# Sums of expert outputs kept in DRAM by adding DMAs, last block on TensorE, first experts reordered, row gather bounded

## The chip, the cores and the metric

One core of one Trainium2 chip runs one program. The metric is the device time of one execution in microseconds, and the median over runs is compared between the kernel before and the kernel changed.

## The reference

The program is one hybrid layer (banded attention, a gated linear recurrence and another gated one), followed by a second block (latent attention and a delta-rule recurrence), whose last part is a mixture of experts. The change lies in that last part and at its two ends. 512 tokens of 1024 elements, 32 experts, each token goes to 4 of them:

```python
def expert_block(args):
    idx, e = args                       # 128 slots of one expert
    u = clamped_swiglu(h_pad[idx] @ w1[e] + b1[e])
    return u @ w2[e] + b2[e]
y_slots = lax.map(expert_block, (slot_tok.reshape(n_blocks, EXPERT_BLOCK), block_expert))
y = jnp.zeros((t + 1, d), jnp.float32).at[slot_tok].add(
    y_slots.reshape(n_slots, d).astype(jnp.float32) * slot_gate[:, None])
...
x = layer_norm(DEEPNORM_ALPHA * x + (1.0 + gt2) * ffn, ln2_g[i], ln2_b[i])
```

So each token's result is the sum of four gated rows from four experts, scaled, added to alpha times the token's own row and normalised. 4 x 512 rows over 32 experts are 64 rows for an expert on average, in blocks of 128 slots; the other slots of a block are unused.

## The kernel before

The whole program is written out by hand, engine by engine, with semaphores; nothing is scheduled by a tool. `experts` (L3039) runs the 32 blocks. For each block, 12 weight chunks of 1 MB each (8 of the first layer, 4 of the second) are loaded by the SP queue into a ring of six places (`c.raw`, "expert_weights" in the trace). ScalarE rounds each chunk to a high part (`high`, L3560, into a ring of four), VectorE forms the low part (`low`, L3367), and TensorE multiplies with both (`chunks`, L3259).

One step `i` of the loop on TensorE is `first_layer(i)`, `turn_next_rows(i)` (it transposes `xg`, the gathered token rows of block i+1, L3247), `second_layer(i)` (the second layer of block i-1) and `turn_own_u(i)`. Steps 2 to 31 run in a hardware loop. A step of the loop on the other engines:

- VectorE: four `low`, `low_u`, three `low`, `linear`, one `low`, `product`, three `low`, `linear`, one `low`, `product`, `low_rows`. Its four first `low` are those of this step's chunks 0 to 3.
- ScalarE: four `high`, `put_y(i-2)`, which copies the finished output of block i-2 from PSUM (banks 6 and 7) to `ysb` (L3582) and sends it to a DRAM table `Y` with one row for each slot (L3584, "slot_outputs" in the trace); then `high_u`, and the other eight `high`.
- GpSimd: waits until `xg` is free, which is when `turn_next_rows(i-1)` has run, in the step before, and fetches the rows of block i+1 for `turn_next_rows(i)`. `fetch` (L3217 to L3222) first loads the 128 token numbers of the block ("block_tokens"), waits for them, and gathers 128 rows by them from `h_rows` ("h_mix<-h_rows"). A slot that is not used holds token 0, so its row is read too.

```python
def step(i):                          # GpSimd
    pool.wait_ge(turned_x.sem, 1 + i)
    fetch(i + 1)
```

In front of the loop, TensorE forms the rows of the first two experts with matmuls against one-hot matrices (`first_rows`, L3323), one after the other, and then runs `first_layer(0)`, `turn_own_u(0)` and step 1. Behind the loop, ScalarE puts out the last two blocks; GpSimd gathers 16 times 128 rows of `Y` (four for each token, L3236), and for each of four tiles of 128 tokens ScalarE, VectorE and TensorE form the gated sum, add the second layer's bias by gates (L3357, L3358), scale, add the token's row, and normalise (`sum_rows` L3516 to L3529, `finish_rstd`, `gain`).

Of the kernel before, what the change touches and what calls it, by code (L numbers as in the profile page):

```python
# [14 lines left out]
ALU = mybir.AluOpType  # L15
# [93 lines left out]
class Core:  # L109


    def __init__(self, nc, ctx):
# [19 lines left out]
        self.stored = Signal(nc, "stored", 16)  # L132
# [4 lines left out]
        self.gathered = Signal(nc, "gathered", 16)  # L137
        self.final_loaded = Signal(nc, "final_loaded", 16)
        self.final_stored = Signal(nc, "final_stored", 16)
        self.bias_stored = Signal(nc, "bias_parts_stored", 16)  # L140
        self.extra = Signal(nc, "outputs_ready")
# [406 lines left out]
def mixers(c, A, mod, b1_parts, Y, y, vec, rows_in):  # L548
# [91 lines left out]
    with ExitStack() as ctx:  # L640
# [57 lines left out]
        with nc.Block("mixers") as block:  # L698

            @block.sync  # L700
            def _(sp):
# [30 lines left out]
                for n in range(RAWS, pieces):  # L732
# [5 lines left out]
                    if 20 <= n < 24:  # L738
                        k = n - 20
                        sp.dma_start(Y[E * CAP:SLOTS, k * 256:(k + 1) * 256].rearrange("(b s) n -> s b n", s=CAP),  # L740
                                     c.zeros[:].unsqueeze(1).broadcast_to([P, EXTRA, 256])).then_inc(c.zero_filled.sem, 16)
# [757 lines left out]
def joined(c, name, weights, h, vec, before, after, done_with):  # L1499
# [27 lines left out]
    x_in, rows_stored, router_in = [own(f"x_{t}_in", 16) for t in range(TT)], own("rows_stored", 16), own("router_in", 16)  # L1527
# [12 lines left out]
    with ExitStack() as ctx:  # L1540
# [11 lines left out]
        with nc.Block(name) as block:  # L1552
# [13 lines left out]
            def _(sp):  # L1566
# [168 lines left out]
            def _(dve):  # L1735
# [12 lines left out]
                def prepare_rows():  # L1748
# [6 lines left out]
                    c.dve(dve, v.tensor_tensor(A_row, A_row, gain, ALU.mult))  # L1755

# [52 lines left out]
                def keep_x(t):  # L1809
# [3 lines left out]
                    scaled(c.x, wide, t, slice(0, D), shift)  # L1813
# [26 lines left out]
def hybrid_then_moe(nc, A, out):  # L1840
    with ExitStack() as ctx:
        c = Core(nc, ctx)
        Y = nc.dram_tensor("slot_outputs", [SLOTS, D], F32).ap()
# [7 lines left out]
        with ExitStack() as entry:  # L1851
            vec = entry.enter_context(nc.sbuf_tensor("enter_rows", [P, 5, D], F32))
            rows_in = Signal(nc, "enter_rows_in", 16)
            done_with = mixers(c, A, mod, bias_rows, Y, h, vec, rows_in)
# [24 lines left out]
        gates_T = ctx.enter_context(nc.sbuf_tensor("gates_by_expert_T", [E, SEQ], F32))  # L1879
        bias2 = ctx.enter_context(nc.sbuf_tensor("bias_2", [E, D], F32))  # L1880
        gate_diag = ctx.enter_context(nc.sbuf_tensor("last_gate_diagonal", [P, TT, P], F32))
        rb = ctx.enter_context(nc.sbuf_tensor("router_b", [P, E], F32))
        h_rows, done_with = mixed(c, A, h, part, vec, bias2, rb)
# [1156 lines left out]

# [638 lines left out]
```

## Time and profile before

| what | value |
|---|---|
| median of 3 runs | 2189.36 us (2186.21 to 2190.55) |
| profiled execution, its own time | 2179.64 us |
| its span, first to last instruction | 2178.0 us |
| mean granted TensorE clock | 0.928 |
| TensorE busy | 1948.8 us (89%) |
| VectorE / ScalarE / GpSimd busy | 1630.3 / 1244.0 / 322.9 us |

PE is TensorE (PEld its weight loads), DVE VectorE, ACT ScalarE, POOL GpSimd; SPq, ACTq are the instructions that issue DMAs on SP and ScalarE. Times in rows are microseconds from the start of the span. Steps 2 to 31 of the loop lie between 1040 and 2090 us.

### The profile page before, as it was taken

To read this page: it belongs to the slowest core of one execution; us is meant where nothing else is said; L and a number is where in the kernel's file an instruction comes from. 1 tells how busy PE (TensorE), PEld (TensorE's weight loads), DVE (VectorE), ACT (ScalarE), POOL (GpSimd) and SP (SyncE) were. 2 spreads that over 40 slices of the span, in tenths; PEclk is the share of its full clock that TensorE was granted. 3 is DMA by queue.
4 is the path that set the end of the run, shared out by engine and by line. 5 is a ranking of instruction groups with operands and counts; after the bars stand their busy time and mean duration, and the time that the engine had idled before them with its cause. 6 is when DMAs were issued, how large, how long until landed. Compare 5 with 4: busy or idle time off the path is not lost.

```text
span 2178.0 us, 26817 instructions
## 1 busy us (share of the span) xinstructions
PE 1948.8 (89%) x9142; PEld 1544.9 (71%) x9142; DVE 1630.3 (75%) x1652; ACT 1244.0 (57%) x1255; POOL 322.9 (15%) x291
## 2 busy tenths in 40 slices
PE   7999888889853798888999999999999999999965
PEld 5766655666641687686888888888888888888851
DVE  5664344853568736777899999999899999999847
ACT  5545555323342132236777777777777777777731
POOL 3436431000000140032000000000000000000012
PEclk9999989989986688978999999999999999999985
DMA  7448423232000101359999999999999999999953
GB/s 207 150 154 271 143 92 122 75 93 58 15 11 0 30 20 47 143 166 323 394 394 389 386 393 382 400 382 400 381 396 388 387 397 381 399 381 400 385 183 128
DMA packets 189918, 536.09 MB, mean 246 GB/s; under 512 B 36146, under 2 KB 60290, under 8 KB 189858
## 3 DMA queue, kind: packets, MB, share of 16 engines
q1 hardware_dynamic: 165506, 461.66, 57.1%
q0 software_dynamic: 17664, 56.86, 7.6%
q10 hardware_dynamic: 6688, 16.79, 1.9%
q8 instruction: 35, 0.57, 0.1%
q14 instruction: 25, 0.20, 0.0%
HBM read 504.92 MB, written 30.33 MB: 246 GB/s over the span
## 4 chain that ended last, share of the span: by engine, by line
PE 52%; DVE 2%; DMA 1%; ACT 0%; issue 0%; POOL 0%; SPq 0%; ACTq 0%; POOLq 0%; DVEq 0%
PE banks L3259 48%; PE banks L3247 2%; PE banks L3323 1%; DMA bias_rows<-bias_parts 1%; PE banks L3253 0%; DVE expert_weights L3516 0%; DMA expert_weights<-slot_outputs,token_slots 0%; DVE x_tokens L3541 0%; DVE out_stats L3526 0%; DVE glu L3516 0%; PE banks L3357 0%; PE banks L3358 0%; ACT weights_hi L3560 0%; DVE expert_weights L3523 0%; DVE expert_weights L3521 0%
## 5 line engine op out<-in xcount | busy, mean ns | idle before, releaser
L3367 DVE TENSOR_TENSOR weights_lo<-expert_weights,weights_hi 128x2048 fp32r<-128x2048 f32 x384 | 878.8, 2290 | 94.6 <-ACT weights_hi L3560 93.7
L3560 ACT ACTIVATE weights_hi<-expert_weights 128x2048 fp32r<-128x2048 f32 x384 | 737.6, 1922 | 227.5 <-PE banks L3259 224.3
L3259 PE MATMUL banks<-weights_hi,rows_hi 128*128 128x512 f32 x1024 | 320.3, 394 | 0.0
L3259 PE MATMUL banks<-weights_hi,rows_lo 128*128 128x512 f32 x1024 | 317.2, 391 | 0.0
L3259 PE MATMUL banks<-weights_lo,rows_hi 128*128 128x512 f32 x1024 | 275.1, 391 | 0.0
L3259 PEld LDWEIGHTS banks<-weights_hi,rows_hi 128*128 128x128 f32 x1024 | 190.7, 189 | 45.5 <-issue 7.5
L3259 PEld LDWEIGHTS banks<-weights_lo,rows_hi 128*128 128x128 f32 x1024 | 192.9, 188 | 40.7
L3259 PEld LDWEIGHTS banks<-weights_hi,rows_lo 128*128 128x128 f32 x1024 | 192.8, 188 | 40.4
L3259 PE MATMUL banks<-weights_hi,u_hi 128*128 128x512 f32 x512 | 161.5, 397 | 3.7 <-ACT weights_hi L3560 3.7
L3259 PE MATMUL banks<-weights_hi,u_lo 128*128 128x512 f32 x512 | 158.8, 392 | 0.0
L3217 POOL DMA_DIRECT2D block_tokens<-slot_tokens x31 | 17.4, 562 | 823.5 <-PE banks L3247 817.2
L3259 PE MATMUL banks<-weights_lo,u_hi 128*128 128x512 f32 x512 | 137.5, 391 | 0.0
L862 PE MATMUL banks<-w_in_parts,hnT_parts 128*128 128x512 f32 (+1 forms) x480 | 126.3, 414 | 0.0
L3259 PEld LDWEIGHTS banks<-weights_hi,u_lo 128*128 128x128 f32 x512 | 96.7, 189 | 20.3
L3259 PEld LDWEIGHTS banks<-weights_lo,u_hi 128*128 128x128 f32 x512 | 96.5, 188 | 20.1
L3259 PEld LDWEIGHTS banks<-weights_hi,u_hi 128*128 128x128 f32 x512 | 94.1, 189 | 21.6 <-ACT weights_hi L3560 3.9
L862 PEld LDWEIGHTS banks<-w_in_parts,hnT_parts 128*128 128x128 f32 x480 | 93.7, 202 | 22.1 <-issue 7.3
L1211 DVE TENSOR_TENSOR w_in_parts<-w_in_landing,w_in_parts 128x1024 fp32r<-128x1024 f32 (+2 forms) x36 | 54.7, 1520 | 73.0 <-ACT w_in_parts L1042 72.9
L2014 PE MATMUL banks<-hT_parts,second_parts 128*128 128x512 f32 x336 | 90.7, 423 | 3.6 <-DVE rwkv_raw L2162 3.6
L862 PE MATMUL banks<-hnT_parts,w_in_parts 128*128 128x512 f32 x336 | 84.0, 403 | 3.8 <-DVE hnT_parts L1417 3.8
L2014 PEld LDWEIGHTS banks<-hT_parts,second_parts 128*128 128x128 f32 x336 | 64.2, 193 | 26.4 <-issue 7.2
L862 PEld LDWEIGHTS banks<-hnT_parts,w_in_parts 128*128 128x128 f32 x336 | 62.7, 191 | 25.9 <-issue 13.2
(567 smaller groups left out, 2800.4 us busy)
## 6 DMA issues: line engine op xcount, KB each, us to landing
expert_weights<-in_exp_w SPq DMA_DIRECT2D x384, 1024.0 KB, 8.4
enter_rows<-in_ada_w POOLq DMA_DIRECT2D x24, 1024.0 KB, 5.7
slot_outputs<-h_mix ACTq DMA_DIRECT2D x32, 512.0 KB, 7.4
slot_outputs<-zeros SPq DMA_DIRECT2D x4, 1920.0 KB, 10.0
w_in_landing<-in_w_in SPq DMA_DIRECT2D x16, 384.0 KB, 3.4
second_landing<-in_w_in SPq DMA_DIRECT2D x12, 512.0 KB, 3.6
x_tokens<-in_x SPq DMA_DIRECT2D x8, 512.0 KB, 6.8
w_in_landing<-in_w_in SPq DMA_DIRECT2D x8, 512.0 KB, 3.7
```

The costliest lines, as they stand in the source:

```text
L862: last = nc.tensor.matmul(out, left, right, start=(k == 0 and r == 1), stop=(k == DT - 1 and p == 1))
L1211: v.tensor_tensor(parts[:, n % PLACES, 1, :, 0:w], raw[:, n % RAWS, :, 0:w], parts[:, n % PLACES, 0, :, 0:w], ALU.subtract).then_inc(lo_re ...
L2014: last = nc.tensor.matmul(c.banks[:, b, :], parts[:, n % PLACES, s, kk, tile(b)], hT[:, r, k, :], start=(k == 0 and r == 1), stop=(k == DT ...
L3217: pool.dma_start(ids[:], slot_ids[bass.ds(i, 1), :, :].rearrange("b s o -> (b s) o"), allow_slow_non_contiguous=True).then_inc(ids_in.sem, 16)
L3247: last = nc.tensor.transpose(turned_bank[:, k, :], src[:, k * P:(k + 1) * P], c.ident[:])
L3259: last = nc.tensor.matmul(c.banks[:, bank + n, :], left[:, 2 * q + kk, :], right[:, q, kk * FF + n * 512:kk * FF + (n + 1) * 512], start=s ...
L3323: last = nc.tensor.matmul(bank[:, k, :], h[:, t, k * P:(k + 1) * P], own_slots[:, i, t, :], start=(t == 0), stop=(t == TT - 1))
L3367: nc.vector.tensor_tensor(w_lo[:, ch % SPLIT, :], c.raw[:, ch % RAW, :], w_hi[:, ch % SPLIT, :], ALU.subtract).then_inc(lo_ready.sem, 1)
L3560: nc.scalar.activation(w_hi[:, ch % SPLIT, :], c.raw[:, ch % RAW, :], ACT.Copy).then_inc(hi_ready.sem, 1)
```

## The change

1. **A DRAM table of sums.** `Y` and its zero fill of four stores (1920 KB each) go; two stores of 128 rows of zeros stay, for spare rows. The stage before stores alpha times the token rows (`sums`, 512 rows and 128 spare ones). In the loop, VectorE instead of ScalarE empties a block's output, scaled by each slot's gate and by the vector of 1 + gt2, and GpSimd adds its 128 rows into `sums` with an indirect DMA that adds. Unused slots add into spare rows. The gates come from a table of pairs (token, gate) in DRAM, fetched per block (`fetch_pair`).
2. **The last block on TensorE.** Its rows aren't added in DRAM; matmuls with a transposed one-hot matrix of gates add them in PSUM, onto the gated second bias. Each tile then needs one load of sums instead of four gathers, and another form of the normalisation.
3. **First experts.** `first_rows(1)` moves behind `first_layer(0)`; on VectorE and ScalarE the copies for expert 1's chunks 0 to 3 are put among the last work of expert 0, and rows are split in halves. `schedule` moves into step 1, with `weigh_last` and `prepare_rows`.
4. **The bound.** The gather of rows gets `bounds_check=SEQ - 1`; unused slots hold numbers from 512 up, so their rows are not read.

```diff
@@ joined, SP @@
-                        sp.dma_start(after["rows"][:, t, :], h[:, t, :]).then_inc(rows_stored.sem, 16)
-                    sp.wait_ge(rows_stored.sem, 16 * TT)
+                        sp.dma_start(after["rows"][:, t, :], h[:, t, :]).then_inc(c.rows_stored.sem, 16)
+                        if t >= 1:
+                            sp.wait_ge(kept.sem, t)
+                            sp.dma_start(after["sums"][:, t - 1, :], c.x[:, t - 1, :]).then_inc(c.sums_stored.sem, 16)
...
@@ experts, GpSimd @@
                     pool.sem_inc(fetches.sem, 1)
-                    nc.gpsimd.indirect_dma_start(xg, None, h_rows, bass.IndirectOffsetOnAxis(ids[:], 0)).then_inc(rows_in.sem, 16)
+                    nc.gpsimd.indirect_dma_start(xg, None, h_rows, bass.IndirectOffsetOnAxis(ids[:], 0), bounds_check=SEQ - 1,
+                                                 oob_is_err=False).then_inc(rows_in.sem, 16)
 
                     pool.wait_ge(rows_in.sem, i * 16 - 16)
 
+                def fetch_pair(b):
+
+                    pool.dma_start(pair[:], blocks[bass.ds(b, 1), :, :].rearrange("b s o -> (b s) o"),
+                                   allow_slow_non_contiguous=True).then_inc(pair_in.sem, 16)
+
+                def add_rows(b):
+
+                    pool.wait_ge(y_taken.sem, 2 + b)
+
+                    pool.sem_inc(fetches.sem, 1)
+                    nc.gpsimd.indirect_dma_start(sums, bass.IndirectOffsetOnAxis(pair[:, 0:1], 0), ysb, None,
+                                                 compute_op=ALU.add).then_inc(y_added.sem, 16)
+
                 def step(i):
-
+                    add_rows(i - 2)
                     pool.wait_ge(turned_x.sem, 1 + i)
                     fetch(i + 1)
-
-
-                further(pool, step, lambda i: pool.wait_ge(y_stored.sem, 32 + i * 16))
-                pool.sem_inc(fetches.sem, 1)
-                for t in range(TT):
-                    for k in range(TOPK):
-                        nc.gpsimd.indirect_dma_start(gathered[t][k], None, Y,
-                                                     bass.IndirectOffsetOnAxis(slots[:, t, k:k + 1], 0)).then_inc(came[t].sem, 16)
...
+                    pool.wait_ge(y_added.sem, i * 16 - 16)
+                    fetch_pair(i - 1)
...
@@ experts, TensorE @@
-                turn_own_u(0)
+                pe.wait_ge(gates_copied.sem, 1)
+                first_rows(1, second_bank)
+                pe.wait_ge(u_ready.sem, 2)
+                turn(first_u, turned_u)
...
+                def last(i):
+                    bias_2((0, 1))
+                    second_layer(pe.snap(i + 1), i * 12 + 8)
+                    bias_2((2,))
+                    pe.wait_ge(last_y.sem, 2)
+                    for t in range(TT):
+                        if t == TT - 1:
+                            bias_2((t,))
+                        for n in range(2):
+                            done = nc.tensor.matmul(c.banks[:, 2 * t + n, :], last_gates_T[:, t, :], ysb[:, n * 512:(n + 1) * 512],
+                                                    start=False, stop=True)
+                        done.then_inc(tile_sums.sem, 1)
...
@@ experts, VectorE @@
+                def put_y(b, finished):
+
+                    dve.wait_ge(used.sem, finished)
+                    dve.wait_ge(pair_in.sem, 16 + b * 16)
+                    nc.vector.scalar_tensor_tensor(out=ysb, in0=y_bank, scalar=pair_f[:, 1:2], in1=vec[:, 2, :],
+                                                   op0=ALU.mult, op1=ALU.mult).then_inc(y_taken.sem, 1)
...
                 def step(i):
                     s0 = first_chunk(i)
                     for k in range(4):
                         low(k, s0 + k)
+                    put_y(i - 2, s0)
                     low_u(i - 1)
...
+                def sum_rows(t):
+
+                    dve.wait_ge(came[t].sem, 16)
+                    dve.wait_ge(tile_sums.sem, t + 1)
+                    c.dve(dve, v.tensor_tensor_reduce(out=c.x[:, t, :], in0=row_sums(t), in1=c.x[:, t, :], scale=1.0, scalar=0.0,
+                                                      op0=ALU.add, op1=ALU.add, accum_out=row_total[:, t:t + 1]))
+                    v.tensor_scalar(less_mean[:, t:t + 1], row_total[:, t:t + 1], -1.0 / D, None, ALU.mult).then_inc(totals.sem, 1)
+                    dve.wait_ge(totals.sem, t + 1)
+                    return v.scalar_tensor_tensor(out=centred[t], in0=c.x[:, t, :], scalar=less_mean[:, t:t + 1], in1=vec[:, 0, :],
+                                                  op0=ALU.add, op1=ALU.mult)
+
+                def finish_rows(t):
+
+                    dve.wait_ge(roots.sem, t + 1)
+                    c.dve(dve, v.reciprocal(inverse[:, t:t + 1], inverse[:, t:t + 1]))
+                    v.scalar_tensor_tensor(out=c.x[:, t, :], in0=centred[t], scalar=inverse[:, t:t + 1], in1=vec[:, 1, :],
+                                           op0=ALU.mult, op1=ALU.add).then_inc(finished.sem, 1)
...
@@ experts, ScalarE @@
-                    if any_y:
-                        put_y(i - 2, s0)
                     high_u(i - 1)
```

GpSimd's instructions for one step of the loop, before ("block_tokens" are the token numbers of a block, "h_mix" the gathered rows):

```order
L3217 DMA block_tokens<-slot_tokens 128x1
L3219 ISA
L3222 DMA h_mix<-h_rows,block_tokens 128x1024
L3114 REGISTER_ALU
L3114 COMPARE_AND_BRANCH
```

And one step of GpSimd now ("token_sums" is the table `sums`, "block_pairs" holds a block's tokens and gates):

```order
L3249 DMA token_sums<-h_mix,block_pairs 640x1024
L3254 REGISTER_ALU
L3229 ISA
L3229 DMA block_tokens<-slot_pairs 128x1
L3231 ISA
L3234 DMA h_mix<-h_rows,block_tokens 128x1024
L3256 ISA
L3241 ISA
L3241 DMA block_pairs<-slot_pairs 128x2
L3120 REGISTER_ALU
L3120 COMPARE_AND_BRANCH
```

The adding DMA now stands ahead of the load of the token numbers and of the gather, and GpSimd executes in order.

VectorE, the beginning of a step of the loop now (the row L3457 is `put_y`; before, u_lo followed the four weights_lo directly):

```order
L3415 TENSOR_TENSOR weights_lo<-expert_weights,weights_hi 128x2048 x2
L3455 REGISTER_ALU
L3456 ISA
L3457 SCALAR_TENSOR_TENSOR h_mix<-banks,block_pairs,final_vectors 128x1024
L3451 TENSOR_TENSOR u_lo<-banks,u_hi 128x1024
L3414 REGISTER_ALU
```

`put_y` stands behind chunk 3's low part and ahead of `low_u` and chunk 4's low part.

## Rows read from the trace of the kernel before

**Rows 1.** The page's first line.

```profile
span 2178.0 us, 26817 instructions
```

**Rows 2.** Windows, one step: length, busy us (instructions) of each engine, clock, DMA share, GB/s.

```profile
1670.01:1705.00 34.99, 34.99 (x168) 28.83 (x168) 31.91 (x19) 26.85 (x18) 2.23 (x2) 1.00 1.01 389
```

**Rows 3.** Waits from 1400 to 2000 us: engine, line, releaser, sum, times, longest.

```profile
POOL block_tokens L3217 <- PE banks L3247: 465.3, 17, 27.4
ACT weights_hi L3560 <- PE banks L3259: 120.9, 155, 0.9
POOL h_mix L3222 <- DMA block_tokens<-slot_tokens: 88.6, 17, 5.9
```

**Rows 4.** Timeline of the step that begins at 1669.94: start, length, engine, line.

```profile
1670.99 1.01 ACT L3582 ACTIVATE h_mix<-banks 128x1024 f32<-128x1024 f32 x1
1671.12 2.29 DVE L3367 TENSOR_TENSOR weights_lo<-expert_weights,weights_hi 128x2048 fp32r<-128x2048 f32 x1 [0.43 <-ACT weights_hi L3560]
1691.95 1.02 PEld L3247 LDWEIGHTS banks<-ident,h_mix 128*128 128x128 f32 x8
1693.88 0.56 POOL L3217 DMA_DIRECT2D block_tokens<-slot_tokens  x1 [27.38 <-PE banks L3247]
1697.22 1.22 DVE L3388 TENSOR_TENSOR rows_lo<-banks,rows_hi 128x1024 fp32r<-128x1024 f32 x1
1699.82 1.67 POOL L3222 DMA_INDIRECT h_mix<-h_rows,block_tokens  x1 [5.38 <-DMA block_tokens<-slot_tokens]
```

**Rows 5.** Line L3222, the gather of rows, all steps: instruction ns, then its landing.

```profile
L3222 POOL DMA_INDIRECT h_mix<-h_rows,block_tokens x31: 995/1859/2156, 1004.6 to 2049.6; - x31
DMA to landing us min/median/max: 7.7/10.0/11.0
```

**Rows 6.** Line L3236, the first of the 16 gathers at the end.

```profile
L3236 POOL DMA_INDIRECT expert_weights<-slot_outputs,token_slots x1: 963/963/963, 2111.1 to 2111.1; - x1
DMA to landing us min/median/max: 4.2/4.2/4.2
```

**Rows 7.** DMA issues from 1400 to 2000 us: count, KB, median us to landing.

```profile
expert_weights<-in_exp_w SPq DMA_DIRECT2D x206, 1024.0 KB, 8.5
slot_outputs<-h_mix ACTq DMA_DIRECT2D x17, 512.0 KB, 7.5
```

**Rows 8.** Timeline of the first experts.

```profile
952.47 16.84 PE L3323 MATMUL banks<-sig,h_mix 128*128 128x128 f32 x128 [0.68 <-DVE sig L3432]
969.24 0.40 PE L3253 MATMUL banks<-bias_rows,ones_bf 3*128 3x512 bf16 x4
1002.34 0.61 PE L3253 MATMUL banks<-bias_rows,ones_bf 3*128 3x512 bf16 x4 [5.10 <-DMA bias_rows<-bias_parts]
1002.65 1.91 ACT L3560 ACTIVATE weights_hi<-expert_weights 128x2048 fp32r<-128x2048 f32 x1 [3.13 <-DMA expert_weights<-in_exp_w]
```

**Rows 9.** The chain that ended last, from 2077 us on: start, length, what.

```profile
2077.19 0.87 PE banks L3247 x8
2078.07 10.92 PE banks L3259 x48
...
2093.55 12.83 PE banks L3259 x48
2106.40 1.03 ACT h_mix L3582
2107.59 2.68 DMA slot_outputs<-h_mix
...
2114.86 6.11 DMA expert_weights<-slot_outputs,token_slots
...
2123.15 2.00 PE banks L3358 x2
...
2130.52 1.24 DVE expert_weights L3521
...
2144.93 3.20 DVE expert_weights L3516
...
2171.11 1.23 DVE x_tokens L3551
```

More of the change, by code:

```diff
@@ L1755, in prepare_rows @@
                     c.dve(dve, v.tensor_tensor(A_row, A_row, gain, ALU.mult))
+                    if not entering:
+                        v.tensor_scalar(gain, gain, ALPHA, None, ALU.mult)
+                        c.dve(dve, v.tensor_scalar(shift, shift, ALPHA, None, ALU.mult))
                 def take(t, n):
@@ L3001, in rwkv_core, with mixed @@
         c.masks.passed(1)
-def mixed(c, A, h, part, final, bias2, rb):
+def mixed(c, A, h, h_rows, sums, part, final, bias2, rb):
     nc = c.nc
-    h_rows = nc.dram_tensor("h_rows", [SEQ, D], F32).ap()
     with ExitStack() as ctx:
@@ L3036, in load_expert_chunk, with experts @@
                      src.rearrange("o p k n -> p (o k) n")).then_inc(c.landed[ch].sem, 16)
-def experts(c, A, h, h_rows, bias_rows, Y, gates, slots, plan, vec, out, gates_T, bias2, gate_diag, rb, done_with):
+def experts(c, A, h, h_rows, bias_rows, sums, gates, slots, plan, vec, out, gates_T, bias2, rb, done_with):
     nc = c.nc
@@ L3481, in _ @@
                 low(7, 7)
-                product(0, 0, False)
-                linear(0, 1, 0)
-                product(0, 1, False)
-                low_rows(1, second_bank)
+                dve.wait_ge(c.rows_stored.sem, 16 * TT)
+                product(0, 0, False, first_u)
+                s0 = first_chunk(1)
+                for k in range(3):
+                    low(k, s0 + k)
+                linear(0, 1, 0)
+                product(0, 1, False, first_u)
+                low(3, s0 + 3)
+                low_first_rows(1, second_bank, 0)
+                low_first_rows(1, second_bank, 1)
+                low_u(0)
+                weigh_last()
+                for k in range(4, 7):
+                    low(k, s0 + k)
+                linear(1, 0, s0)
+                low(7, s0 + 7)
+                product(1, 0, True)
+                schedule()
+                for k in range(8, 11):
+                    low(k, s0 + k)
+                linear(1, 1, s0)
+                low(11, s0 + 11)
+                product(1, 1, True)
+                low_rows(2)
+                prepare_rows()
                 def step(i):
@@ L3504, in last @@
+                def finish_rows(t):
[3 more added lines that the diff above has]
+                                           op0=ALU.mult, op1=ALU.add).then_inc(finished.sem, 1)
                 def last(i):
+                    for k in range(3):
+                        low(8 + k, i * 12 + 8 + k)
+                    put_y(i - 1, first_chunk(i) + 12)
@@ L3543, in _ @@
-                dve.wait_ge(c.final_loaded.sem, c.final_loaded.at(4))
-                for t in range(TT):
-                    sum_rows(t)
-                    if t >= 1:
-                        gain(t - 1)
-                    finish_rstd(t)
-                gain(TT - 1)
-                dve.wait_ge(gained.sem, TT)
-                nc.vector.tensor_tensor(c.x[:, TT - 1, :], c.x[:, TT - 1, :], vec[:, 1, :], ALU.add).then_inc(summed.sem, 1)
+                    low(11, i * 12 + 11)
+                    dve.wait_ge(used.sem, i * 12 + 12)
@@ new lines, in last @@
+                    dve.wait_ge(y_added.sem, i * 16)
+                    for n in range(2):
+                        cols = slice(n * 512, (n + 1) * 512)
+                        v.tensor_tensor(ysb[:, cols], y_bank[:, cols], vec[:, 2, cols], ALU.mult).then_inc(last_y.sem, 1)
+                    for t in range(TT):
+                        c.dve(dve, sum_rows(t))
+                        if t >= 1:
+                            finish_rows(t - 1)
+                    finish_rows(TT - 1)
+                further(dve, step, last)
```

329 lines of the change are left out of this document (175 added, 154 removed).

## The prediction, blind

> **What bounds the kernel now.** First the windows, for the share of each engine in a step: over one period of 34.99 us TensorE is busy 34.99 us at clock 1.00, VectorE 31.91, ScalarE 26.85, GpSimd 2.23, and the DMA engines are at 1.01 with 389 GB/s [rows 2]. Then the waits: none of TensorE's is in the list; ScalarE waits for TensorE in pieces of 0.9 us at most, and GpSimd waits 27.4 us in each step until the gathered rows have been transposed, and 5.9 for the token numbers [rows 3]. So the 30 loop steps are bound by TensorE, with the DMA engines full beside it. A change helps there only if it shortens TensorE's work (none does), and hurts as soon as TensorE waits. Last the chain at the end, for what lies open there [rows 9].
>
> The one input of TensorE that this change touches in a step is the gathered rows. At present their chain is early. GpSimd issues the token numbers of step 1670's fetch at 1693.88, right behind the transposes of that step, and the gather at 1699.82 (5.94 later) [rows 4]; it lands 10.0 later (7.7 to 11.0) [rows 5], near 1709.8. The rows are wanted at the next step's transposes, 1691.95 + 34.99 = 1726.94: slack 17.1 us. That slack is why GpSimd's waits cost nothing.
>
> **The tail: -47.4 us.** Before, the last block's u is turned at 2078.07 + 10.92 + 0.87 = 2089.86; then follow the second layer until 2106.38, the copy, the store's landing, 16 gathers and their landing (6.11 after the last issue), four tiles, of which VectorE ends the last at 2171.11 + 1.23 = 2172.34, and the store of the output, 5.66 to the span's end of 2178.0 [rows 1, 9]. Now: `put_y(30)` and `low_u` stand between, some 3.2 us with `last` behind (1.2 + 1.2 by [rows 4] and two hand-overs; before the gap was 3.7, 2089.86 to 2093.55), so TensorE starts at 2093.0. Its four chunks take 10.9 instead of 12.83 if they come as those of 2078.07 did: 2103.9. Copying block 31 to SBUF in two halves is 1.5: 2105.4. The first tile's two matmuls, as L3358 x2 in [rows 9], 2.0: 2107.4. VectorE then does for each of four tiles a reducing add from PSUM, a centring and a gain. Added rows of such forms are 1.2 to 1.6 each; I take 4.35 us a tile, 17.4 for four, in place of the four rounds that now take from 2123.15 to 2172.34 (49.2): 2124.8. Plus 5.66: 2130.5. The adding DMA of block 30 and the loads of sums lie beside the chunks: issued near 2093, landing 10.0 + 4.2 later by [rows 5, 6], 2107.2 and thus just hidden; without that cover up to 4 us. Gain 47.5, taken as 47.4; bounds 40 and 52.
>
> **The head: 0.** Two groups of 128 matmuls of 8.4 us each (16.84 between them) ran ahead of the bias at 969.24; the second now stands behind `first_layer(0)`. But step 1's first bias begins at 1002.34, after 5.10 us of waiting for its DMA, and ScalarE's `high` at 1002.65 after 3.13 of waiting for chunk 3's weights [rows 8]: weights, not TensorE, set this place. Taking TensorE's start 5 us earlier frees the ring's places sooner, but the loads run at the full rate already. I take -0.9 for it and as much for the added hand-overs (`weigh_last`, a turn of gates). Bounds -5 and +4. The two stores of `sums` and the missing 7.7 MB of zero fill lie beside earlier stages, in which I found nothing waiting for them: 0.
>
> **The loop: VectorE, ScalarE, DMA: 0.** VectorE gains a `put_y` of 1.22 (the L3388 form, also out of PSUM [rows 4]): 31.91 + 1.3 = 33.2 of 34.99; it stays below. ScalarE loses the 1.01 of L3582. DMA bytes: before 12 x 1024 KB and 512 in and 512 out; now the gather brings 64 of 128 rows on average (256 KB), and the add writes 512 KB and must read as much of the table if the adding costs traffic: 13.4 to 13.9 MB against 13.6. At 389 GB/s, 13.9 MB take 35.6 us, so the worst is +0.6 a step (rival below), covered by how early the weights land (8.5 us after the issue [rows 7], into a ring of six).
>
> **The loop: the fetch chain: +78 us.** Here is the new wait. GpSimd's step now starts with `add_rows(i-2)`, which waits for `put_y(i-2)` of this very step, and everything behind it on GpSimd waits too: the pair, the token numbers, the gather. And what is gathered is wanted by the transposes of the same step: before, the fetch was issued in the step before that one. In the times of the step of [rows 4]:
> - chunk 3's low part ends at 1671.12 + 2.29 = 1673.41; `put_y` 1.22 and a hand-over: 1674.7.
> - GpSimd issues the add 0.9 later at most (as from the end of the weight loads, 1692.97, to 1693.88): 1675.4. Its issue takes 1.67 to 1.86 [rows 4, 5]: token numbers at 1677.3.
> - If nothing queues: + 5.94 = 1683.2, + gather 10.0 = 1693.2, which is 1.3 after 1691.95; with the quickest landing of 7.7 it is 1.0 early. So without any new contention the chain is on the edge.
> - If the token numbers queue behind the add's packets: no row shows an adding DMA. Lower bound of its landing 4.2, a gather with no weights beside it [rows 6]; nearest row 10.0, 128 rows of 4 KB by numbers, beside the weights [rows 5]; a plain store of 512 KB takes 7.5 [rows 7]. Upper, if each row moves twice: 10.0 + (10.0 - 4.2) = 15.8. I take the nearest, 10.0: it lands at 1685.4, and the gather is issued 0.7 later, 1686.1. The gather itself: 7.7 (minimum) to 10.0; with half of its rows skipped I take 8.5. Rows in SBUF at 1694.6, TensorE starts its transposes 2.7 late.
>
> There the whole engine waits: the transposes stand ahead of `second_layer(i)`. What it does not get back, since every chunk behind is its own work, and the ring ties VectorE's next chunk 3 to TensorE's progress, so each step pays it: 29 steps (2 to 30; the fetch of the last step has unused slots only) x 2.7 = 78. Both ends: 0 (rows in time), and 8.5 (the add at 15.8). It is not a loss elsewhere: the pair's load comes behind the gather and lands near 1700.4, wanted by the next `put_y` near 1708: hidden.
>
> A rule speaks for the upper end. The Trainium skill, "Collectives: The Full Stack", section "Part 3: Why 7× under link rate — side-by-side accounting", says that an add in the DMA engine is slower because it needs two source reads, with a measured ratio of 1.93. No row here shows an adding DMA; by that rule the add would land nearer 15.8 than 10.0, which is rival D.
>
> And one speaks against the bound's gain. The Trainium skill, "DMA: Bandwidth & Descriptors", section "The descriptor swizzle", says that partitions 0 to 63 are served by engines 0 to 7 and the others by 8 to 15, so a block's used slots, which come first, would keep half the engines as loaded as before. No row before tells; it gives rival E.
>
> **Sum.** The profiled execution's own time 2179.6 - 47.4 + 0 + 78 = 2210.2. The median of the runs, 2189.4, is 9.7 above it: 2219.9, so **2220**.
>
> **The rivals.** What moves the total is the stall S in a step: time = 2142 + 29 S, and it breaks even at S = 47.4 / 29 = 1.6.
> - A, forecast: S of 1.8 to 3.5, 2194 to 2244. For it: the sum above. 0.27.
> - B, the rows are in time: S = 0, **2142**, faster. It needs the add not to hold up the token numbers (4.2 instead of 10.0 is enough: 1679.6 is then before their own landing), and a gather quicker than 8.7, which halving its rows makes likely. Against it: the DMA share of 1.01 [rows 2], in which everything queues. 0.24.
> - C, a small stall: about 1.0, 2171; within 0.2% of no change for 1.5 to 1.8. 0.13, of it 0.04 within.
> - D, the add moves its rows twice: between 5 and 8.5; at half of the added 5.8 the chain ends 2.9 later, S = 5.6, 2304; in full 2389. Against it: a part of 10.0 is fixed time which doesn't double. 0.19.
> - E, skipping half the rows doesn't make the gather quicker, since those that remain sit in half of the queues: gather 10.0, S = 4.2, 2264. For it: the landing hardly varies (7.7 to 11.0, median 10.0 [rows 5]). 0.12.
> - F, rows in time, but the reading for the adds makes DMA the bound: 30 x 0.6 = 17, 2159. For it: share 1.01; against it: the weights' lead. 0.05.
>
> **How the numbers follow.** Faster by over 0.2% (about what a measurement of this kernel can tell from no change): B, F and most of C, 0.38. Within: 0.04. Slower: A, D, E, 0.58. Range: it reaches down through B with the larger bounds of tail and head (2142 - 9 = 2133) and up to D's likelier half (2305), which leaves out some 0.05 below and 0.09 above. A's own range is 2185 to 2250.
>
> **What the profile of the changed kernel should show.** A wait of TensorE's transposes in every step, for the DMA of the rows, of about 2.7 us, and a period near 37.7. The add landing about 10 us after its issue, and the gap from the issue of the token numbers to the gather grown from 5.94 to about 9. `put_y` on VectorE at about 1.2, with no wait for its pair. Step 1's first bias still near 1001 to 1003. From the last turn of u to the end about 41 us instead of 88.1. Wrong would be: a period of 35.0 with no wait of TensorE (B); a period of 40 or more with the add landing 13 us or later (D); or a wait of ScalarE for weights that sets the period (F).

## The result, and the profile after

The changed kernel takes 2209.01 us (median of 4 runs, 2200.55 to 2218.76) against 2187.78 us before (4 runs, 2176.32 to 2190.55): ratio 1.0109, 95% interval 1.0077 to 1.0142. It is slower by 21 us; 2220 was forecast, range 2133 to 2305.

The page of the changed kernel, its first line (before: [rows 1]):

```profile
span 2209.8 us, 26937 instructions
```

Windows of one step of the loop, columns as in [rows 2]:

```profile
1750.00:1786.56 36.56, 35.21 (x164) 28.73 (x164) 33.16 (x20) 26.06 (x17) 4.97 (x4) 1.00 1.01 366
```

The period is 36.56 instead of 34.99, and TensorE, which was busy all of it, is idle for 1.35. VectorE has 33.16 where 33.2 was forecast. Waits from 1400 to 2000 us (before: [rows 3], where no wait of TensorE was listed):

```profile
POOL token_sums L3249 <- DVE h_mix L3457: 275.6, 16, 18.6
ACT weights_hi L3655 <- PE banks L3280: 166.2, 178, 3.3
POOL block_pairs L3241 <- DMA h_mix<-h_rows,block_tokens: 121.1, 16, 7.9
POOL h_mix L3234 <- DMA block_tokens<-slot_pairs: 106.7, 14, 8.5
...
PEld banks L3268 <- DMA h_mix<-h_rows,block_tokens: 30.9, 16, 2.6
PE banks L3268 <- DMA h_mix<-h_rows,block_tokens: 24.1, 16, 2.1
```

The last two rows are the stall: the transposes wait for the gathered rows in each of 16 steps. The timeline of one step (VectorE's end of chunk 3, `put_y`, then GpSimd; before: [rows 4]):

```profile
1651.53 2.29 DVE L3415 TENSOR_TENSOR weights_lo<-expert_weights,weights_hi 128x2048 fp32r<-128x2048 f32 x1 [0.42 <-ACT weights_hi L3655]
1653.74 1.28 DVE L3457 SCALAR_TENSOR_TENSOR h_mix<-banks,block_pairs,final_vectors 128x1024 f32<-128x1024 f32 x1
1655.84 1.63 POOL L3249 DMA_INDIRECT token_sums<-h_mix,block_pairs  x1 [17.05 <-DVE h_mix L3457]
1656.90 1.18 POOL L3229 DMA_DIRECT2D block_tokens<-slot_pairs  x1
1666.50 1.29 POOL L3234 DMA_INDIRECT h_mix<-h_rows,block_tokens  x1 [8.42 <-DMA block_tokens<-slot_pairs]
1675.54 0.59 POOL L3241 DMA_DIRECT2D block_pairs<-slot_pairs  x1 [7.75 <-DMA h_mix<-h_rows,block_tokens]
```

One chain without a gap: low part, `put_y`, add, token numbers, gather, landing. And the DMA issues from 1400 to 2000 us (median to landing; before: [rows 7]):

```profile
expert_weights<-in_exp_w SPq DMA_DIRECT2D x195, 1024.0 KB, 8.0
...
token_sums<-h_mix,block_pairs POOLq DMA_INDIRECT x17, 8.6
block_tokens<-slot_pairs POOLq DMA_DIRECT2D x17, 0.5 KB, 7.9
h_mix<-h_rows,block_tokens POOLq DMA_INDIRECT x16, 8.4
```

**Where the time is**, in the two profiled executions (31.8 us apart in span; the medians are 21.2 apart), cut at four events of TensorE:

| stretch | before | after | difference | forecast |
|---|---|---|---|---|
| start to the first matmul of the experts (count of members) | 948.5 | 964.3 | +15.8 | 0 |
| to step 1's first bias | 53.8 | 52.8 | -1.0 | 0 |
| to the last turn of u | 1087.5 | 1153.0 | +65.5 | +78 |
| to the end | 88.2 | 39.7 | -48.5 | -47.4 |

The first line moves with the execution: those stages run the same matmuls, but at a granted clock of 0.82 against 0.91 from 260 to 350 us, and 0.92 against 1.00 from 780 to 850. With these stages as in the changed kernel the event falls anywhere from 949.8 to 964.3 (all profiles with them), with the stages of the kernel before at 948.5 and, in experiment 5, at 962.9. So no part of the 15.8 can be put down to the change, and the loop is best compared by itself. The other three lines make +16.0; the medians say +21.2, and +30.6 was forecast.

The loop's 65.5 divide so, by the distances from bias to bias: step 1 +0.3; step 2 +12.0 (47.02 us long); then 28 steps with +53.1, median 36.60, so 1.6 each and 8 more in three steps (38.89, 38.94 and 40.61 long); the last step 0, as forecast. The long steps show something that the forecast lacked. Windows of one of them:

```profile
1674.85:1713.70 38.85, 36.77 (x164) 30.15 (x165) 33.11 (x20) 26.12 (x16) 4.24 (x4) 0.96 0.97 345
1637.50:1674.85 37.35, 35.21 (x164) 28.73 (x164) 33.72 (x22) 26.52 (x17) 4.12 (x4) 1.00 1.00 365
```

The lower row, the earlier in time, ends with a wait of 2.13 us for the rows. In the step behind it (the upper row) the same 164 matmuls take 36.77 instead of 35.21 us, at clock 0.96. The upper row ends with a wait of 2.08, and behind that one the clock was 1.00 (35.21 busy): the length of a wait alone does not tell whether the clock falls.

**The tail.** The end of the chain, VectorE's first and last work on tiles:

```profile
2186.15 1.29 DVE L3639 TENSOR_TENSOR h_mix<-banks,final_vectors 128x512 f32<-128x512 f32 x2 [10.84 <-PE banks L3280]
...
2189.98 1.22 DVE L3615 CUSTOM_DVE_ANT_0 x_tokens<-banks,x_tokens 128x1024 f32<-128x1024 f32 x1 [2.54 <-PE banks L3402]
...
2205.47 1.28 DVE L3626 SCALAR_TENSOR_TENSOR x_tokens<-expert_weights,inverse_root,final_vectors 128x1024 f32<-128x1024 f32 x1
```

From the first reducing add to the end of the last gain 16.8 us (17.4 forecast) for four tiles, where four tiles took 49.2 before.

### The profile page after: what moved, and what is told of

Its sections match the earlier page's. It is cut to its first block, busy times and chain, and to the rows that moved or that the text cites. A ratio compares the mean times of both kernels' runs of the same rounds, so it can differ in the third digit from the quotient of the medians.

```text
span 2209.8 us, 26937 instructions
## 1 busy us (share of the span) xinstructions
PE 1952.8 (88%) x9143; PEld 1549.6 (70%) x9143; DVE 1639.3 (74%) x1676; ACT 1214.0 (55%) x1223; POOL 369.6 (17%) x339
## 3 DMA queue, kind: packets, MB, share of 16 engines
q10 hardware_dynamic: 2080, 0.01, 0.1%
## 4 chain that ended last, share of the span: by engine, by line
PE 24%; DMA 22%; issue 3%; DVE 3%; POOL 1%; POOLq 0%; DVEq 0%
PE banks L3280 20%; DMA h_mix<-h_rows,block_tokens 11%; DMA block_tokens<-slot_pairs 11%; PE banks L3268 3%; DVE h_mix L3457 2%; POOL token_sums L3249 1%; PE banks L3274 0%; DVE expert_weights L3619 0%; DVE weights_lo L3415 0%; DVE x_tokens L3615 0%; DVE x_tokens L3626 0%; POOLq L3229 0%; PE banks L3402 0%; PE banks L3365 0%; DVE bias L3553 0%
## 5 line engine op out<-in xcount | busy, mean ns | idle before, releaser
L3249 POOL DMA_INDIRECT token_sums<-h_mix,block_pairs x31 | 50.4, 1627 | 553.4 <-DVE h_mix L3457 536.1
L3268 PE MATMUL banks<-ident,h_mix 128*128 128x128 f32 x496 | 68.1, 282 | 52.5 <-DMA h_mix<-h_rows,block_tokens 52.5
L3280 PEld LDWEIGHTS banks<-weights_hi,u_lo 128*128 128x128 f32 x512 | 98.1, 192 | 21.2
L3268 PEld LDWEIGHTS banks<-ident,h_mix 128*128 128x128 f32 x496 | 57.4, 144 | 68.9 <-DMA h_mix<-h_rows,block_tokens 64.8
L1209 DVE TENSOR_TENSOR w_in_parts<-w_in_landing,w_in_parts 128x1024 fp32r<-128x1024 f32 (+2 forms) x36 | 49.6, 1381 | 74.6 <-ACT w_in_parts L1040 74.5
L3234 POOL DMA_INDIRECT h_mix<-h_rows,block_tokens x31 | 53.6, 1729 | 239.8 <-DMA block_tokens<-slot_pairs 214.6
```

Of the source, the lines that this page charges most:

```text
L1209: v.tensor_tensor(parts[:, n % PLACES, 1, :, 0:w], raw[:, n % RAWS, :, 0:w], parts[:, n % PLACES, 0, :, 0:w], ALU.subtract).then_inc(lo_re ...
L3234: nc.gpsimd.indirect_dma_start(xg, None, h_rows, bass.IndirectOffsetOnAxis(ids[:], 0), bounds_check=SEQ - 1, oob_is_err=False).then_inc(ro ...
L3249: nc.gpsimd.indirect_dma_start(sums, bass.IndirectOffsetOnAxis(pair[:, 0:1], 0), ysb, None, compute_op=ALU.add).then_inc(y_added.sem, 16)
L3268: last = nc.tensor.transpose(turned_bank[:, k, :], src[:, k * P:(k + 1) * P], c.ident[:])
L3280: last = nc.tensor.matmul(c.banks[:, bank + n, :], left[:, 2 * q + kk, :], right[:, q, kk * FF + n * 512:kk * FF + (n + 1) * 512], start=s ...
```

## The experiments

All start from the changed kernel unless said otherwise; ratios are to the kernel before, run on the same chip. "Excess" is the sum of bias-to-bias distances over 34.99 in steps 3 to 30 of the profiled execution (after: 53.1; before: -0.1).

**1. fetch_first.** The fetch put ahead of the add.

```diff
 def step(i):
-    add_rows(i - 2)
     pool.wait_ge(turned_x.sem, 1 + i)
     fetch(i + 1)
+    add_rows(i - 2)
```

> GpSimd's step fetches the rows of block i+1 ahead of add_rows(i-2), as the kernel before did; nothing else is changed. Theory 1 (the fetch chain stands behind put_y and the adding DMA): TensorE's transposes no longer wait, the period falls from about 36.5 to 35.0, the long step at the start (47.0 us) goes too, and of the 65.5 us that the loop lost nearly all come back: 2209 - 65 = 2144, 0.980 of before. Rival 2 (the DMA engines, which now also read for the adds, are the bound): a period of 35.6 or more stays, with waits of ScalarE for weights: 2160 or more.

Measured: 2153.02 us, 0.9836 (0.9814 to 0.9857). The waits of TensorE for rows are gone, step 2 is 34.97 long, the loop 1096.1 (after 1153.0). So Theory 1 holds for 57 of the 65.5 us. But an excess of 8.6 stays, with five steps of 36.2 to 36.6. Waits from 1100 to 2080 us:

```profile
ACT weights_hi L3655 <- PE banks L3280: 151.7, 166, 2.3
ACT weights_hi L3655 <- DMA expert_weights<-in_exp_w: 93.3, 111, 2.5
...
PE banks L3274 <- DMA bias_rows<-bias_parts: 7.9, 8, 1.5
```

and its DMA queues and issues, 1400 to 2000 us:

```profile
q1 hardware_dynamic: 55621, 213.10, 92.0%
q0 software_dynamic: 6000, 13.40, 9.9%
...
expert_weights<-in_exp_w SPq DMA_DIRECT2D x203, 1024.0 KB, 12.5
```

Weights that landed in 8.5 us before the change now take 12.5, ScalarE waits for them (it did not before), and in 8 steps the first layer's bias, which comes in the same queue, is late for TensorE. Those 7.9 us are the only waits of TensorE in these steps, and nearly the whole excess of 8.6. That is rival F, in part: the queue is late, but what stops TensorE is the bias.

**2. fetch_after_wait.** GpSimd waits for `put_y(i-2)`, then fetches, then adds.

```diff
-    add_rows(i - 2)
     pool.wait_ge(turned_x.sem, 1 + i)
+    pool.wait_ge(y_taken.sem, i)
     fetch(i + 1)
+    add_rows(i - 2)
```

> GpSimd waits for put_y(i-2) as the changed kernel does, but then fetches, and adds only when the rows have landed. It keeps the wait and takes away the adding DMA ahead of the token numbers. Theory 1a (queueing behind the add makes the rows late, 1.1 for its issue and some 2.5 for its packets): token numbers issued at put_y's end + 0.8, landing 5.9 later, the gather 8.4: 2.2 us ahead of the transposes, no stall, about 2144 to 2155. Theory 1b (the wait for put_y alone is enough): token numbers land no quicker than behind the add, a stall of about 0.5 to 1.5 stays in each step, 2165 to 2190.

Measured: 2142.61 us, 0.9816 (0.9787 to 0.9845); excess 5.2, waits for rows 4.4 us in the whole loop, in 6 of its steps. ScalarE waits 4.3 us for weights, against 93.3 in experiment 1. Its GpSimd in one step:

```profile
1643.32 0.56 POOL L3229 DMA_DIRECT2D block_tokens<-slot_pairs  x1 [7.81 <-DVE h_mix L3458]
1649.04 2.89 POOL L3234 DMA_INDIRECT h_mix<-h_rows,block_tokens  x1 [5.16 <-DMA block_tokens<-slot_pairs]
1659.17 1.65 POOL L3249 DMA_INDIRECT token_sums<-h_mix,block_pairs  x1 [7.25 <-DMA h_mix<-h_rows,block_tokens]
```

5.7 us from the issue of the token numbers to the gather, against 9.6 with the add ahead of them. So 1a, nearly: the wait for `put_y` alone leaves the rows just in time in most steps (no stall was expected). The add's issue (1.06) and the queueing behind it (3.9, this step against that) are what make them late.

**3. no_bound.**

```diff
-nc.gpsimd.indirect_dma_start(xg, None, h_rows, bass.IndirectOffsetOnAxis(ids[:], 0), bounds_check=SEQ - 1,
-                             oob_is_err=False).then_inc(rows_in.sem, 16)
+nc.gpsimd.indirect_dma_start(xg, None, h_rows, bass.IndirectOffsetOnAxis(ids[:], 0)).then_inc(rows_in.sem, 16)
```

> The changed kernel without the bound on the gather: the rows of unused slots (they exist, and are zeros) are read too. Forecast by its own step (skipping half the rows makes the gather quicker, 8.5 instead of 10.0): the stall grows by 1.6 us in each of 29 steps, 2209 + 46 = 2255. Rival E (the gather is no quicker for the bound): 2209, landing unchanged at 8.4.

Measured: 2207.98 us, 1.0119 (1.0085 to 1.0153), gather 8.4 to landing as with the bound. In this stalled loop rival E's premise is right, and my step on the bound wrong: skipping half of the rows does not make the gather land sooner. With the fetch put first it does, by 1.2 to 1.4 us: 7.5 with the bound (experiments 1, 8, 9), 8.7 and 8.9 without it (7, 10). By "DMA: Bandwidth & Descriptors" of the Trainium skill, section "The descriptor swizzle", partitions 0 to 63 are served by engines 0 to 7, so the rows that remain keep half of the engines as busy as before. The landings here (8.4 and 8.4) agree with that, those of the loop without a stall do not, and no run here tells the engines apart. In the profiled execution the loop is also shorter without the bound, 1144.0 us against 1153.0, a difference that the medians don't show.

**4. plain_store.**

```diff
 nc.gpsimd.indirect_dma_start(sums, bass.IndirectOffsetOnAxis(pair[:, 0:1], 0), ysb, None,
-                             compute_op=ALU.add).then_inc(y_added.sem, 16)
+                             ).then_inc(y_added.sem, 16)
```

> The indirect DMA of a block's rows stores them instead of adding them, so that the sums are wrong: each row of the table holds the last block stored only. It prices the adding. Theory (the adding costs little: the add lands in 8.5, in the middle of what stores and gathers take): landing 8.0 to 8.5, period and time as the changed kernel's, 2205 to 2212. Rival D (it reads what it adds to, and that costs up to twice): landing 5 to 6.5, token numbers earlier by 1.5 or more, the stall gone, 2165 or less.

Measured: 2165.75 us, 0.9896 (0.9859 to 0.9934). Its DMA issues:

```profile
token_sums<-h_mix,block_pairs POOLq DMA_INDIRECT x17, 6.9
block_tokens<-slot_pairs POOLq DMA_DIRECT2D x17, 0.5 KB, 6.2
```

The store lands in 6.9 where the add took 8.6, the token numbers behind it in 6.2 instead of 7.9, and the median period is 34.98. What I expected under "the adding costs little" missed: 1.7 us of adding is all of the typical stall. It is not the whole loss: ten steps still wait 0.5 to 1.8 us for rows (excess 14.4), and step 2 waits 10.4 as before.

**5. before_late_fetch.** The kernel before, with one wait added.

```diff
 def step(i):
     pool.wait_ge(turned_x.sem, 1 + i)
+    pool.wait_ge(y_stored.sem, i * 16)
     fetch(i + 1)
```

> The kernel before, in which GpSimd's step now waits for the store of block i-2's output before it fetches. No adding DMA, no new tail: only the place of the fetch is made late. Theory 1 (the loss is the place of the fetch, whatever stands there): the store is issued at 1672.0 of the step shown and lands 7.5 later, the token numbers are issued at 1680.4, the gather at 1686.3, rows at 1696.3, a stall of 4.4 us in each step; 2187 + 29 x 4.4 = 2315, period 39.4. Rival (the loss has to do with the adding DMA itself): no change, 2187.

Measured: 2343.9 us, 1.0726 (1.0688 to 1.0765); median period 40.91, waits of up to 4.6. The place of the fetch alone makes the loss, with no adding DMA in the program. The waits are 4.1 us in the median, near the 4.4 expected, but a typical step loses 5.9. Windows of the whole stretch and of two single steps, behind waits of 4.22 and 3.67 us, say why:

```profile
1400.00:2000.00 600.00, 545.95 (x2460) 444.31 (x2459) 480.97 (x271) 405.11 (x255) 39.48 (x30) 0.97 0.92 341
1877.15:1918.09 40.94, 36.80 (x164) 29.90 (x164) 32.01 (x19) 27.01 (x17) 2.87 (x2) 0.96 0.90 334
1559.19:1596.24 37.05, 35.20 (x164) 28.73 (x164) 30.28 (x18) 26.32 (x16) 2.38 (x2) 1.00 0.94 347
```

In the second row the work of 34.99 us takes 36.80 at clock 0.96: of the 5.9, 4.1 are the stall proper and 1.8 the longer work behind it. It does not follow every wait: in the third row, behind 3.67, the clock is 1.00. The forecast 2315 left this out, and 2343.9 was measured.

**6. ids_ahead.** The token numbers are loaded ahead of the wait for `put_y`; the gather stays behind the add (`gather` is `fetch` from its wait for `ids_in` on).

```diff
 def step(i):
+    pool.dma_start(ids[:], blocks[bass.ds(i + 1, 1), :, 0:1].rearrange("b s o -> (b s) o"),
+                   allow_slow_non_contiguous=True).then_inc(ids_in.sem, 16)
     add_rows(i - 2)
     pool.wait_ge(turned_x.sem, 1 + i)
-    fetch(i + 1)
+    gather(i + 1)
```

> The changed kernel, but the token numbers are loaded before GpSimd waits for put_y; the gather still stands behind the adding DMA. It tells what a gather costs that queues behind the add: issued at 1676.6 of the step of the kernel before. Theory A (packets of one queue go one behind the other): the gather lands with the add or later, 12 to 15 us after its issue, near 1690: no stall or one under 1 us, 2144 to 2165. Theory B (they go side by side): landing 8.4 as now. In both the loop has its period of 35.0 again, or nearly.

Measured: 2155.25 us, 0.9863 (0.9832 to 0.9893). The gather behind the add lands in 10.4 us (median), neither 12 to 15 nor 8.4: it queues in part. The rows are in time again (1.0 us of waits in all), but the period is not: median 35.69, excess 17.6. TensorE waits 14.9 us for the bias, in 21 steps, and ScalarE 137.4 us for weights, the most of all versions.

**7. fetch_first_no_bound.** Experiments 1 and 3 together.

> The kernel with the fetch put first, and without the bound: 128 rows are gathered instead of 64 on average, 256 KB more in a step. There the chain that ended last goes by weight loads in the loop, at a DMA share of 1.02. Theory (the DMA engines have just become the bound there, so bytes count): up to 0.26 MB / 378 GB/s = 0.7 us in each step, 2153 + 10 to 20 = 2163 to 2173. Rival (bytes of the gather don't matter even there): 2153.

Measured: 2137.64 us, 0.9788 (0.9752 to 0.9824). Both theories missed: it isn't slower but quicker, and in the profile its loop has no excess at all (-0.5). Its queues, 1400 to 2000 us:

```profile
q1 hardware_dynamic: 56365, 215.96, 91.0%
q0 software_dynamic: 5986, 17.86, 11.7%
```

More bytes and more engine time for the gather, yet weights land in 10.4 instead of 12.5, ScalarE waits 28.3 us for them instead of 93.3, and TensorE waits for nothing in steps 3 to 30.

**8. first_rows_back.** Experiment 1, and on TensorE:

```diff
 first_rows(0, turned_bank)
+pe.wait_ge(gates_copied.sem, 1)
+first_rows(1, second_bank)
 pe.wait_ge(c.pool_ready.sem, c.pool_ready.at(1))
 pe.sem_inc(y_taken.sem, 1)
 first_layer(0, 0, False)
-pe.wait_ge(gates_copied.sem, 1)
-first_rows(1, second_bank)
```

> The kernel with the fetch put first, in which TensorE forms the rows of expert 1 ahead of expert 0's first layer again, as before. It prices the reordering of the first experts. Forecast of the head (step 1's start is set by weight loads, not by TensorE): step 1's first bias comes 0 to 2 us later than with the new order, 2153 to 2155. Rival (TensorE's order sets it): 7 to 8 us later, 2161.

Measured: 2154.18 us, 0.9876 (0.9847 to 0.9905); from the count of members to step 1's bias 57.8 us, against 52.0 to 53.3 in the eleven profiles with the new order. The reordering is worth some 5 us, between my forecast (0 to 2) and the rival (7 to 8).

**9. fetch_first_again.** Experiment 1 once more, beside 10.

> The kernel with the fetch put first and with the bound, once more, on the same chip as the version without it: 2150 +- 6, with some long steps of 36.2 to 36.6 and an excess over 34.99 of 5 to 10 us in the loop, if what the first profile showed is the kernel's and not that execution's.

Measured: 2149.46 us, 0.9819 (0.9794 to 0.9844), excess 7.0, weights 12.3 to landing. The long steps belong to the kernel.

**10. no_bound_bias_early.** Experiment 7, and in SP's `first_layer`:

```diff
 for k in range(8):
-    if k == 4:
+    if k == 0:
         sp.wait_ge(b1_used.sem, i)
         bias_1(e)
```

> The fetch put first, no bound, and SP issues the first layer's bias ahead of the layer's chunk 0 instead of chunk 4. The bias was the input of TensorE that came late (by 0.3 to 1.5 us, 8 times in 28 steps) where the weights came late. Theory: without the bound no step is long, so an earlier bias brings nothing: 2138 like the version without it, period 34.97. This is also the version that the runs point to as the quickest; against the fetch put first with the bound: 10 to 15 us less. If the bound were worth its bytes it would be 10 us more.

Measured: 2142.63 us, 0.9784 (0.9761 to 0.9807), excess -0.5. As without the earlier bias (0.9788), which brings nothing here, where TensorE waits for nothing anyway. ScalarE waits 70.2 us for weights in this version and weights take 11.9 to land, with no long step: late weights by themselves don't lengthen a step. The earlier bias was not tried with the bound, where the bias is what TensorE waits for. Against 9 the medians are 6.8 us apart and the intervals overlap; the loops (1087.0 and 1094.2) are 7.2 apart.

**11. half_gather.** Experiment 1 with a gather of slots 0 to 63 alone and no bound.

```diff
-nc.gpsimd.indirect_dma_start(xg, None, h_rows, bass.IndirectOffsetOnAxis(ids[:], 0), bounds_check=SEQ - 1,
-                             oob_is_err=False).then_inc(rows_in.sem, 16)
+nc.gpsimd.indirect_dma_start(xg[0:CAP // 2, :], None, h_rows,
+                             bass.IndirectOffsetOnAxis(ids[0:CAP // 2, :], 0)).then_inc(rows_in.sem, 16)
```

> The fetch put first, and a gather of slots 0 to 63 only, without a bound: it leaves out the rows of slots 64 to 127, so that blocks with more than 64 tokens are wrong. It moves as few bytes as the bounded gather (64 rows), and they go to the same partitions. Theory P (the bound's loss is the skipped entries themselves, or how they are handled): no long steps, 2130 to 2140, as without the bound. Theory Q (the loss is that rows go to half of the partitions only, an uneven load on the DMA engines): long steps and 2150, as with the bound.

Measured: 2134.13 us, 0.9754 (0.9734 to 0.9774). The time speaks for P. But the profiled loop has an excess of 3.3 with one step of 36.72, TensorE waits 3.1 us for the bias, weights land in 12.7, and ScalarE waits 97.2 us for them, as with the bound: that speaks for Q. It does not settle the matter.

**12. fetch_first_plain.** Experiments 1 and 4 together.

> The fetch put first, with the bound, and a plain indirect store in place of the adding one (each row of the table holds the last block stored only, so the sums are wrong). It asks what makes the DMA engines the bound there. Theory (the adding costs the engines time that isn't in the bytes: landing 8.5 against 6.9): weights land in about 8.5 instead of 12.5, no long step, 2136 to 2142. Rival (the store alone suffices, with the bound): long steps stay, 2150.

Measured: 2135.46 us, 0.9771 (0.9746 to 0.9796); excess -0.5, weights 7.3 to landing. Its queues, 1400 to 2000 us:

```profile
q1 hardware_dynamic: 56469, 216.33, 94.8%
q0 software_dynamic: 5984, 13.43, 5.8%
```

The same 13.4 MB in the software queue take 5.8% of the 16 engines' time; with adding they took 9.9%. The difference is 4.1% of 600 us, over 17 adds 1.45 us of all engines each. Without it no step is long, so the adding is one condition of the late biases of experiment 1. It isn't enough alone: experiments 7 and 10 add as well, without the bound, and experiment 2 adds, with the bound, but only once the rows have landed, and there TensorE waits 0.2 us for the bias.

## Why the prediction was right, point by point

**The mechanism.** That the fetch stands behind `put_y` and the add, that the rows come late for the transposes of the same step, and that each step pays: shown, by the waits of the profile, by 1 and 2 (the loss goes when the order is undone) and by 5 (it comes into the old kernel when its fetch is made late). The effective stall is 65.5 / 29 = 2.26 us a step, 2.7 was forecast; rival A, 2194 to 2244, holds with 2209. The typical step taken alone does not: a wait of 1.4 us and a loss of 1.6 are rival C's, at break-even.

**The terms of the chain.** Medians of the steps after, by the forecast's own items:

| item | forecast | measured |
|---|---|---|
| end of `put_y` to the add's issue | 0.7 | 0.82 |
| to the token numbers' issue | 1.9 | 1.06 |
| to the gather's issue | 8.8 | 9.0 |
| to the rows | 8.5 | 8.3 |
| from `put_y`'s end to the transposes, without a wait | 17.2 | 17.8 |
| late | 2.7 | 1.4 |

Two sizes were off. The issue of an indirect DMA reads 1.63 long in the trace, but GpSimd starts the next 1.06 after it, so the duration of such a row is not the time for which the engine is taken; and VectorE's chunk 3 and `put_y` come half a microsecond earlier against TensorE. The 8.5 for the gather was right by the wrong reason: in the stalled loop it is no quicker for the bound (experiment 3), but gathers land in 8.4 there with 128 rows too, not in 10.0.

**What made up for it.** The typical step loses 1.6, so 29 steps would have lost 46. Against 49.5 gained in tail and head that is nearly no change: the direction itself rests on what the forecast lacked. Step 2 loses 12.0 by itself, and the waits of 2.13 (twice), 3.80 and 10.36 us are each followed by a step's work at clock 0.95 or 0.96, 1.5 to 1.6 longer. The forecast had the typical loss too large (2.7 for 1.6), and took all steps as alike and the clock as constant. These errors have opposite signs, so that 2209 lies close to 2220, and on the same side of 2188, is in part luck. The 9.7 added from the profiled execution to the median belonged to that execution too: the changed kernel's profiled one lay 2.5 above its median. In step 2 GpSimd's gather reads 7.07 us long and its rows come 13.5 after its issue:

```profile
1063.97 6.69 DVE L3415 TENSOR_TENSOR weights_lo<-expert_weights,weights_hi 128x2048 fp32r<-128x2048 f32 x3
...
1073.97 6.69 DVE L3415 TENSOR_TENSOR weights_lo<-expert_weights,weights_hi 128x2048 fp32r<-128x2048 f32 x3
```

```profile
1064.83 1.17 POOL L3229 DMA_DIRECT2D block_tokens<-slot_pairs  x1
1074.51 7.07 POOL L3234 DMA_INDIRECT h_mix<-h_rows,block_tokens  x1 [8.50 <-DMA block_tokens<-slot_pairs]
```

VectorE runs there without a gap, having fallen behind through the work put into step 1, and `put_y(0)` is some 3 us later in its step too. In experiments 3 and 4, whose step 2 is 48.4 long, the gather reads 6.96 and 8.21. That VectorE's density lengthens it is argued from these rows, not tested.

**The tail**, -47.4 forecast, -48.5 measured: the gap ahead of TensorE's chunks 3.3 for 3.2, the chunks 12.65 for 10.9 (they ran no quicker than before), the tiles 16.8 for 17.4, the last store 3.1 for 5.66.

**The head**, 0 forecast, -1.0 measured, which is no more than two profiles of the old head differ by (53.8 before, 52.8 in experiment 5). The reason given was wrong in part: with TensorE's old order (8) it would be 5 us worse, so there the weights alone do not set step 1's start. What else in the new head costs the 4 to 5 us that this order gives back wasn't tried.

**The adding DMA.** I took its landing as a gather's, 10.0; it is 8.6. Rival D had the landing at 15.8, which did not come; against the plain indirect store (6.9) it is 1.25 times as long. But D's premise holds for the engines' time. Over 600 us, 17 plain stores of 512 KB take 3.6% of it in the kernel before (its third queue, 8.91 MB), and adding costs 4.1% on top (12 against 1), so by this estimate an add takes 7.7 / 3.6 = 2.1 times a store. The same estimate from 7 against the kernel before, both with whole gathers (11.7% - 4.6%), gives 2.0, and from the changed kernel against 4 (10.6% - 5.7% on top) 2.4. The Trainium skill, "Collectives: The Full Stack", section "Part 3: Why 7× under link rate — side-by-side accounting", has a measured ratio of 1.93 between collectives without and with an add, for its two source reads; the estimates here are of that size. The bytes counted do not show it: experiment 7 and the kernel before both move 390 GB/s from 1400 to 2000 us (233.82 and 234.22 MB), with and without adds.

**The bound.** It brings nothing while the kernel stalls (1.0119 without it, 1.0109 with it), and with the fetch first the loop is 7 to 10 us longer with it, in each of three profiles (experiments 1, 8, 9: 1094.2 to 1096.7), than without (7, 10: 1086.9 and 1087.0). What TensorE waits for there is the bias: 7.9, 7.0 and 6.4 us of excesses of 8.6, 8.9 and 7.0. A skipped entry is not free: from 1400 to 2000 us GpSimd's queue has 6000 packets with the bound and 5986 without it, though 4.5 MB less, and 1061 more packets are under 512 B (62 for each gather), while the gather of 64 slots (11) has 4896. Whether these packets or the uneven load make the bias late stays open.

**The best version** that keeps the result right is the fetch first with the gather unbounded: 2137.64 us, 0.9788 of the kernel before (7), and 0.9784 with the earlier bias (10). Experiment 2, 0.9816, is not clear of them (their intervals overlap). The changed kernel's gain was there all along, 48 us in the tail; its order on GpSimd spent 57 of the 65 that the loop lost.

## What to carry to other kernels

When a queue gets a new first instruction, look at what stands behind it and for which step that is wanted: a fetch that was a whole step ahead had 17 us of slack, and lost it to a wait for this step's work and to the DMA that this work starts. Put what is wanted soonest first, and the write that nobody waits for last. An adding DMA should be counted by engine time, about twice a store here by estimate, in a loop whose DMA share is already 1.0, since the bytes per second hide it.

## What the runs showed of the hardware that was not expected

- Behind waits of TensorE of 2.13 and 3.80 us the next step ran at a granted clock of 0.95 to 0.96 (36.8 us busy for 35.2), but behind one of 2.08, and in experiment 5 behind one of 3.67, at 1.00. With waits near 4 in most steps the clock was 0.97 on average, and a typical stall of 4.1 cost 5.9.
- An indirect add of 128 rows of 4 KB lands in 8.6 us where the same indirect store lands in 6.9 (with the fetch first 9.9 and 7.4), and takes 1.45 us more of all 16 engines.
- A gather of 128 rows by numbers of which half are skipped by a bound landed no sooner than one of all 128 in the stalled loop (8.4 and 8.4), but sooner with the fetch first (7.5 against 8.7 and 8.9). It made 62 more packets under 512 B.
- GpSimd's issue of a gather, 1.0 to 3.1 us in the other steps of the same versions, read 7 to 8 us in step 2 of three versions (changed kernel, 3 and 4).
- In untouched stages the granted clock differed between executions (0.82 and 0.91 in the same 90 us), and the start of the experts moved by up to 14.5 us between profiles with the same stages in front.
